# Split-precision projection on Trainium2: products grouped by operand, and a second token rounding moved ahead of two weight roundings

### Which function is being tuned?

```python
h = _rmsnorm(x, norm1_g)
z = jnp.einsum('btd,de->bte', h, w_in)          # one projection for all heads, float32
qa, ka, va, qm, km, vm, om, gif, ga, gb = jnp.split(z, offs, axis=-1)
...
ya = jnp.einsum('bte,ed->btd', o_att, w_att_out)
yb = jnp.einsum('bte,ed->btd', sigmoid(om) * h_m, w_m_out)
x = x + jnp.einsum('btd,de->bte', sigmoid(ga) * ya + sigmoid(gb) * yb, w_o)
x = x + jnp.einsum('btf,fd->btd', silu(h2 @ w_gate) * (h2 @ w_up), w_down)
```

### Which lines change?

In each half of a split unit the four high products now come first, after a wait for x_hi alone and, in a piece's first unit, for each w_hi; then the four with w_lo, each with its wait where the piece is new; then a wait for x_lo and the four with x_lo. In piece km the first two steps go by pairs of blocks (high 0, 1, remainders 0, 1, high 2, 3, remainders 2, 3). The units that use the weighted keys (pe_pre) wait for x_lo only before their x_lo products. At the opening, ScalarE rounds the second halves of tokens 0 and 1 before the weights 6 and 7 instead of after them, and VectorE makes the remainder of weights 4 before it scales these tokens.

```diff
-        for k in ks:
-            half, kk = divmod(k, KD // 2)
-            if kk == 0:
-                pe.wait_ge(s["xl_set"], self.turns[u, half])
-            if new:
-                pe.wait_ge(s[("wl_even", "wl_odd")[k % 2]], KD // 2 * q + k // 2 + 1)
...
-            pe.matmul(out, x_hi, w_hi, start=(k == 0), stop=False)
-            pe.matmul(out, x_hi, w_lo, start=False, stop=False)
-            last = pe.matmul(out, x_lo, w_hi, start=False, stop=(k == KD - 1))
-            if q == 0 and kk == KD // 2 - 1:
+        for half in sorted({k // (KD // 2) for k in ks}):
+            slot, mine = self.x_slot(u, half), range(half * KD // 2, (half + 1) * KD // 2)
+            x_hi, x_lo = self.x_hi[q][:, slot], self.x_lo[q][:, slot]
+            pe.wait_ge(s["xh_set"], self.turns[u, half])
+            for group in (mine[0:2], mine[2:4]) if q == 0 else (mine,):
+                for k in group:
+                    if new:
+                        pe.wait_ge(s["wh_set"], KD * q + k + 1)
+                    pe.matmul(out, x_hi[:, k % 4, :], self.w_hi[q][:, k, :], start=(k == 0), stop=False)
+                for k in group:
+                    if new:
+                        pe.wait_ge(s[("wl_even", "wl_odd")[k % 2]], KD // 2 * q + k // 2 + 1)
+                    pe.matmul(out, x_hi[:, k % 4, :], self.w_part(self.w_lo, p, k), start=False, stop=False)
+            pe.wait_ge(s["xl_set"], self.turns[u, half])
+            for k in mine:
+                last = pe.matmul(out, x_lo[:, k % 4, :], self.w_hi[q][:, k, :], start=False, stop=(k == KD - 1))
+            if q == 0:
                 last = self.pe_logits(unit.i, half)
...
@@ split_w_act
         for k in range(half * KD // 2, (half + 1) * KD // 2):
+            if q == 0 and k == 6:
+                self.split_x_act(0, 1)
+                self.split_x_act(1, 1)
...
@@ norm_act_first
         self.split_w_act(0, 1)
-        self.split_x_act(0, 1)
-        self.split_x_act(1, 1)
...
@@ norm_dve_all
+        self.split_w_lo(dve, 0, 4)
         self.first_gain(0, 1)
         self.first_gain(1, 1)
-        self.split_w_dve(0, 1)
+        for k in range(5, KD):
+            self.split_w_lo(dve, 0, k)
```

More of the change, by code:

```diff
@@ L433, in pe_split @@
         q = SPLIT.index(p)
-        for k in ks:
-            half, kk = divmod(k, KD // 2)
-            if kk == 0:
-                pe.wait_ge(s["xl_set"], self.turns[u, half])
-            if new:
-                pe.wait_ge(s[("wl_even", "wl_odd")[k % 2]], KD // 2 * q + k // 2 + 1)
-            w_hi, w_lo = self.w_hi[q][:, k, :], self.w_part(self.w_lo, p, k)
-            slot = self.x_slot(u, half)
-            x_hi, x_lo = self.x_hi[q][:, slot, kk, :], self.x_lo[q][:, slot, kk, :]
-            pe.matmul(out, x_hi, w_hi, start=(k == 0), stop=False)
-            pe.matmul(out, x_hi, w_lo, start=False, stop=False)
-            last = pe.matmul(out, x_lo, w_hi, start=False, stop=(k == KD - 1))
-            if q == 0 and kk == KD // 2 - 1:
+        for half in sorted({k // (KD // 2) for k in ks}):
[15 more added lines that the diff above has]
+            if q == 0:
                 last = self.pe_logits(unit.i, half)
-            if k == KD // 2 - 1:
+            if half == 0:
                 last.then_inc(s[unit.half[0]], 1)
@@ L457, in pe_pre @@
         half = unit.i % 2
-        pe.wait_ge(s["xl_set"], self.turns[u, half])
+        x_hi, x_lo, out = self.x_hi[0][:, half], self.x_lo[0][:, half], self.ps[:, u % 2, 0:CW]
+        pe.wait_ge(s["xh_set"], self.turns[u, half])
         for m in range(4):
@@ L461, in pe_pre @@
                 pe.wait_ge(s["kwl_set"], m + 1)
[L462 to L465, removed]
+            pe.matmul(out, x_hi[:, m, :], self.kw_hi[:, m, :], start=(m == 0), stop=False)
+            pe.matmul(out, x_hi[:, m, :], self.kw_lo[:, m, :], start=False, stop=False)
+        pe.wait_ge(s["xl_set"], self.turns[u, half])
+        for m in range(4):
+            last = pe.matmul(out, x_lo[:, m, :], self.kw_hi[:, m, :], start=False, stop=(m == 3))
         return last
```

### What did one profiled run look like?

How to read it: one execution, slowest core, us unless ns; L and a number is a source line. 1 busy time by engine, 2 the same in 40 slices (tenths; PEclk the granted TensorE clock), 3 DMA queues, 4 the chain that set the end, 5 groups by cost and what they waited for, 6 DMA issues and landing times.

```text
span 589.3 us, 9542 instructions; the slowest of 8 cores (585.2 to 589.3 us)
## 1 busy us (share of the span) xinstructions
PE 567.7 (96%) x3968; PEld 473.9 (80%) x3968; DVE 295.0 (50%) x551; ACT 180.6 (31%) x365; POOL 106.6 (18%) x79
## 2 busy tenths in 40 slices
PE   2899999999999999999999999999999999999998
PEld 2678887888877788875444589988899999999998
DVE  3369588936567746685689563144644220000000
ACT  3354465444045355431122112235521110000000
POOL 1134435631276434400000000000000000000000
PEclk9899999999999999999999999999999999999999
DMA  6999293620347529748869558587349999976860
GB/s 168 269 309 299 98 264 72 178 55 0 100 117 184 103 71 215 91 148 208 268 190 315 183 198 265 178 241 260 92 162 298 342 338 313 293 262 205 239 198 13
DMA packets 21867, 114.94 MB, mean 195 GB/s; under 512 B 2960, under 2 KB 5904, under 8 KB 12816
## 3 DMA queue, kind: packets, MB, share of 16 engines
q1 hardware_dynamic: 21824, 114.33, 67.7%
HBM read 111.68 MB, written 13.64 MB: 213 GB/s over the span
## 4 chain that ended last, share of the span: by engine, by line
PE 82%; DVE 10%; DMA 3%; issue 2%; ACT 2%; POOL 0%; SPq 0%; DVEq 0%; ACTq 0%
PE ps L420 41%; PE ps L443 7%; PE ps L444 7%; PE ps L445 7%; DMA w<-i_w_pieces 3%; DVE acc L1739 2%; DVE sc L1488 2%; PE ps L463 1%; PE ps L1473 1%; PE ps L1549 1%; PE ps L1300 1%; PE ps L532 1%; PE ps L465 1%; PE ps L464 1%; PE ps L385 1%
## 5 line engine op out<-in xcount | busy, mean ns | idle before, releaser
L443 PE MATMUL ps<-w_hi,x_hi 128*128 128x512 f32 x208 | 86.8, 417 | 16.3 <-DVE w_lo L604 13.1
L640 POOL TENSOR_TENSOR x_lo<-xa,x_hi 128x512 fp32r<-128x512 f32 x52 | 77.0, 1482 | 129.5 <-ACT x_hi L632 129.4
L444 PE MATMUL ps<-w_lo,x_hi 128*128 128x512 f32 x208 | 83.7, 403 | 0.0
L445 PE MATMUL ps<-w_hi,x_lo 128*128 128x512 f32 x208 | 83.5, 402 | 0.0
L443 PEld LDWEIGHTS ps<-w_hi,x_hi 128*128 128x128 f32 x208 | 40.0, 192 | 28.1 <-issue 13.5
L420 PE MATMUL ps<-w,xr 128*128 128x512 f32 x136 | 60.3, 595 | 0.0
L1739 DVE SCALAR_TENSOR_TENSOR acc<-w,xs,acc 128x512 f32<-128x512 f32 x67 | 58.7, 876 | 2.6 <-DMA w<-i_w_pieces 0.3
L632 ACT ACTIVATE x_hi<-xa 128x512 fp32r<-128x512 f32 x52 | 32.4, 629 | 82.2 <-PE ps L445 57.7
L420 PEld LDWEIGHTS ps<-w,xr 128*128 128x128 f32 x136 | 25.4, 190 | 29.7 <-issue 29.7
L445 PEld LDWEIGHTS ps<-w_hi,x_lo 128*128 128x128 f32 x208 | 40.1, 193 | 9.6
L444 PEld LDWEIGHTS ps<-w_lo,x_hi 128*128 128x128 f32 x208 | 40.2, 193 | 7.9
(11 more groups left out here) (304 smaller groups left out, 925.7 us busy)
## 6 DMA issues: line engine op xcount, KB each, us to landing
w<-i_w_pieces SPq DMA_DIRECT2D x43, 1024.0 KB, 8.8
w_last<-i_w_pieces SPq DMA_DIRECT2D x9, 1024.0 KB, 9.5
kmt<-i_w_pieces SPq DMA_DIRECT2D x8, 1024.0 KB, 10.3
w_late<-i_w_pieces SPq DMA_DIRECT2D x8, 1024.0 KB, 9.3
xt<-i_xt SPq DMA_DIRECT2D x12, 512.0 KB, 10.7
w<-i_w_down SPq DMA_DIRECT2D x7, 704.0 KB, 7.4
xa<-i_xa SPq DMA_DIRECT2D x6, 512.0 KB, 14.9
w_late<-i_w_down SPq DMA_DIRECT2D x4, 704.0 KB, 7.7
```

What stands on the lines that cost most here:

```text
L443: pe.matmul(out, x_hi, w_hi, start=(k == 0), stop=False)
L444: pe.matmul(out, x_hi, w_lo, start=False, stop=False)
L445: last = pe.matmul(out, x_lo, w_hi, start=False, stop=(k == KD - 1))
L640: pool.tensor_tensor(self.x_lo[q][:, slot], self.x_part(v, half), self.x_hi[q][:, slot].bitcast(F32), ALU.subtract).then_inc(s["xl_set"], 1)
```

### How fast was the old version?

| what | value |
|---|---|
| profiled execution | 591.12 us, span 589.3 us on its slowest core |
| TensorE (PE) busy | 567.7 us, 96% of the span |
| VectorE, ScalarE, GpSimd busy | 295.0, 180.6, 106.6 us |
| PE waits for w_lo | 13.1 us in 5 waits, the longest 11.0 us (the start) |
| PE waits for x_lo | 3.1 us in 2 waits, the longest 2.5 us |
| 10.90 to 16.20 us | PE busy 5.22 of 5.30 us, 12 products of 512 columns |
| 23.30 to 26.80 us | PE busy 3.48 of 3.50 us, 8 such products, granted clock 0.51 |
| 26.80 to 29.00 us | granted clock 1.00 |
| last logit product of unit 0, first half; unit 1, first half; unit 0, second half; begins at | 17.04, 20.60, 28.43 us |

### Faster or slower?

Change in run time: -0.67%.

The kernel after takes 587.58 us (median of 4 runs, 586.88 to 587.93), the one before beside it 591.59 us: ratio 0.9933, 95% interval 0.9916 to 0.9951. The prediction was 588.8 us. In some executions the cores of one die ran at a lower clock throughout; those are left out of every comparison, and where none other was left, only the trace of undisturbed cores is read.

A forecast was written before the change was run, and what follows sets the result against it. TensorE was taken as the bound, busy 567.7 us of 589.3 us. Start 0.5 + second half 3 - vm1 0.4 - other tails 0.2 gave 2.9 us won: 588.8 us, 8 in 10 between 587.0 and 591.0 us.

The forecast's parts named there:

- the 3 us: Unit 0's second half: rounding its tokens before weights 6 and 7 ends the 2.50 us idle wait for x_lo; 3 us won.
- The start: Kernel opening: high products can start about 0.7 us earlier, but each waits for its own rounded block; 0.5 us counted.
- The size of the second half's gain: Opening: five products and the logits after the last remainder end near 25.3 us instead of 28.4 us; 3 us won.
- the new pace: Unit 0's second half: rounding of weights 6 and 7, after unit 1's first half, becomes the limit at about 21.4 us.
- The term that was too small: Unit 0's second half: weights 6 and 7 rounded at about 21.4 us, their last remainder near 23.4 us.
- The low clock: Opening, 23.3 to 26.8 us: granted clock 0.51 costs some 1.5 us; about half of that loss was left in.
- The rival: Units 0 and 1: short waits keep the clock low, 24 products at 0.43 us; 593.2 us; chance of slower 0.07.
- nothing later was waited for: After the opening, up to 150 us: TensorE waits for nothing in this path; x_hi waits for TensorE.
- The later pieces: After the opening: a loss of about 0.4 us in vm1 and some 0.2 us for other tails.
- the longer tail: vm1: the last remainder, waited for until 193.49 us, has five products behind it instead of three; costs about 0.4 us.

### Why was the prediction right in its time and only in part in its cause?

The time, 588.8 us with a range of 587.0 to 591.0 us, held: 587.58 us was measured. The main cause of the gain is the grouped order of the products with a wait of its own for each operand: alone, with ScalarE and VectorE opening as before, it took 585.99 us beside 590.5 us, ratio 0.9927, and 0.9931 when repeated, against 0.9933 for the whole change. The distances below are means over the eight cores of one traced execution; a half of a unit ends where its last logit product begins.

**What ends the wait of unit 0's second half.** The prediction put the 3 us down to the tokens being rounded ahead of the weights 6 and 7. That these weights delay x_lo was right: that move alone, with the products in the order of before, shortened the distance from the end of unit 1's first half to that of unit 0's second half from 7.71 to 5.17 us. The step failed in making this move the cause of the gain. The grouped products alone bring the same distance to 4.94 us and both together to 5.46 us, so the gains do not add, and the move is not needed: without it, TensorE starts on x_hi instead of x_lo, and eight of the half's twelve products run while GpSimd makes x_lo. In time the move alone had a ratio of 0.9976, a third of the gain, as the start, the wait for x_lo at unit 2 and the later pieces are left. Beside the grouped products it exchanges a wait that follows the landing of the weights for a fixed one, because the weights 6 and 7 are then held behind unit 1's tokens.

**The start.** The prediction counted 0.5 us for the earlier first product. It is 0.73 us nearer to the first rounded weights on every core (0.77 instead of 1.50 us), but the end of that half is not: from the first product to the half's end 6.52 instead of 5.60 us, so the sum is 7.29 against 7.10 us. Nothing was won on the mean; core by core the sum goes from 6.23 to 9.01 us with the landing of the weights, the longest on a core that waits another 1.32 us for its second pair of rounded weights.

**The size of the second half's gain.** Predicted 3 us; the distance from unit 1's first to unit 0's second half fell from 7.71 to 5.46 us, 2.25 us. That the weights 6 and 7 would set the new pace was right: 0.32 us of wait for their rounding and 0.36 us for their remainders. The term that was too small is the making of these: on core 0, which the prediction had read, the remainders 6 and 7 took 1.96 us, beside GpSimd's x_lo from 20.34 to 21.62 us, where they had taken 1.29 us before. They were done 3.5 us after the end of unit 1's first half (19.32 to 22.78 us) and not the 2.8 us forecast (20.6 to 23.4 us); the 2.0 us from there to the end of the half were as forecast.

**The low clock.** The prediction left half of the 1.5 us that the low clock costs in. In the traced execution after, all cores have a mean granted clock of 1.000. Before, six of eight fell to the lower of the two levels, 1.2 GHz (granted 0.51 of 2.4 GHz), after waiting 2.3 to 4.6 us; over 22 runs of before 81 of 176 spans of a core show it, with the products alone 1 of 40, with the whole change 4 of 32. The Trainium skill, "TensorE: Matmul & The Clock Gate", section "What's actually happening", has the same two levels and lets the gate follow how busy the engine has been; the traces agree, with a clock of 0.51 behind the wait and 1.00 where ten idle-time products filled it. Filling the wait in that way in the kernel before won 0.8 us (ratio 0.9986). The rival, that the short waits of the new order keep the clock low through both units (put at a loss of 1.5 us; 24 products at 0.195 us more, less the gain of 2.9 us, would be 1.8 us), did not come about as a whole. It shows on one core of eight in a repeat of the whole change: behind waits of 0.32 and 0.73 us in unit 0's second half the clock was 0.50 from 23.4 to 26.7 us, and the distance to the half's end was 6.79 us.

**What was left out.** A wait of 0.65 us for x_lo at unit 2 in before is gone, and the distance to the end of that unit's first half fell from 4.57 to 3.92 us. The prediction said that nothing later was waited for, though the profile of before has two waits for x_lo (3.1 us, the longest 2.5 us).

**The later pieces.** Predicted was a loss, 0.4 us in vm1 for the longer tail of products behind the last remainder and 0.2 us elsewhere. Measured was a gain of 0.84 us between the ends of the five split pieces, 0.42 of it in vm1 and 0.29 in v0; with the grouped order only in the first piece, these 0.84 us were absent, and with it only in the later pieces they were there. The tail is longer, as forecast: the next unit's first product begins 1.42 us behind the last remainder instead of 0.94 us. But the eight remainders of vm1 take 9.51 instead of 10.39 us with the grouped order and 10.39 us when it is put back there alone, and 0.88 less 0.48 us is the gain in vm1. GpSimd's timeline gives the likely reason; it was not tried by itself. Before, with VectorE's remainders running from 183.05 to 193.44 us:

```profile
189.99 1.45 POOL L640 TENSOR_TENSOR x_lo<-xa,x_hi 128x512 fp32r<-128x512 f32 x1 [0.86 <-ACT x_hi L632]
191.40 1.49 POOL L1216 TENSOR_TENSOR km_own<-km_own,wexp 128x512 f32<-128x512 f32 x1
```

After, with the remainders running from 179.10 to 188.61 us:

```profile
186.50 1.56 POOL L649 TENSOR_TENSOR x_lo<-xa,x_hi 128x512 fp32r<-128x512 f32 x1 [1.32 <-ACT x_hi L641]
188.02 1.49 POOL L1225 TENSOR_TENSOR km_own<-km_own,wexp 128x512 f32<-128x512 f32 x1
```

The unit's first half ends later against the remainders, so the next x_hi and x_lo come later (this x_lo 7.40 instead of 6.94 us behind the first remainder's start), and less of GpSimd's work lies beside VectorE's: within VectorE's eight remainders GpSimd was busy for 8.5 us before (0.82 + 1.54 + 1.69 + 1.49 + 1.45 + 1.49) and 7.7 us after (0.82 + 1.54 + 1.68 + 1.49 + 1.56 + 0.59). The Trainium skill, "SBUF — State Buffer", section "Who interferes with whom", states that a VectorE instruction with two inputs in SBUF contends with a GpSimd instruction that reads SBUF. The traces agree: one such remainder takes 0.69 us in the opening beside no GpSimd work; of the eight here two took 0.68 us and six 1.37 to 1.79 us before, three 0.68 us and five 1.37 to 1.77 us after. Every short one begins while GpSimd stands idle and every long one while it is at work; the third short one (185.65 us) falls into GpSimd's pause from 185.18 to 186.50 us, which was 0.86 us long before. In v0, on core 0, two halves of before begin 0.36 and 0.42 us behind the last product instead of 0.23 us, just after their x_lo is done (97.90 and 107.30 us), and none does after; that this is its 0.29 us was not tried by itself.

**The sum.** Predicted 0.5 + 3 - 0.4 - 0.2 = 2.9 us. Measured in the traces -0.2 + 2.25 + 0.65 + 0.84 = 3.5 us, with the two untouched steps between them taking 0.06 us more; a 0.4 us earlier landing of the first weights in the traced execution is not the change's. The time itself fell by 4.0 us (591.59 to 587.58 us). Two gains fell short and two that were not forecast made up for them, so that the time came so near was in part luck.

### What carries over to other kernels?

Where an engine works in order, put the work that needs the operand made last at the end of the group and wait for each operand only there: the products that need less then cover its making, and here moving the producer itself earlier added nothing any more. Before moving a step forward on a producing engine, look at what it waits for, as everything behind it on that engine takes over that wait. A prediction of a sum should also name which of two parts of a change ends the wait; here either could, and only running each alone showed that.

### What had not been expected of the hardware

The granted clock made the cores of one execution differ: before, waits of 2.17 us (core 3) and 1.51 us (core 6) left it at 1.000, and 2.32 us on core 2 did not; the spans with the lower clock were 2.65 us longer on the mean (587.82 against 585.17 us). The length of the wait alone does not decide: with the products alone, repeated, the clock was 0.50 from 21.2 to 24.5 us on a core behind a wait of 1.77 us, and stayed at 1.00 on two cores behind waits of 2.60 and 2.42 us. As the time is that of the slowest core, ending such a wait on every core is worth more than its mean: with the products alone the mean span of a core fell by 3.3 us (586.39 to 583.09 us), the time by 4.5 us (590.5 to 585.99 us). The landing of the first weights differed by 2.2 us between cores of one execution (first w_hi at 7.28 to 9.51 us before). And VectorE's eight remainders in vm1 took 0.88 us less, to 0.01 us alike on cores 0 and 5, with nothing of VectorE's own work changed there.
